# Moving two thirds of the adaLN modulation product from TensorE to GpSimd column sums

### What does this kernel compute?

```python
mod = (c @ w_ada + b_ada)[:, None, :]
sh_m, sc_m, gt_m, sh_f, sc_f, gt_f = jnp.split(mod, N_MOD, axis=-1)
h = rms_norm(x, g_norm_mix) * (1.0 + sc_m) + sh_m
proj = h @ w_in
# ... sliding-window attention y_a, indexer-selected attention y_b ...
up = jnp.einsum('bsnw,nwd->bsnd', branches, w_branch)
merged = jnp.sum(sigmoid(gate_logits) * up, axis=2)
x = x + gt_m * (merged @ w_out)
h2 = rms_norm(x, g_norm_ffn) * (1.0 + sc_f) + sh_f
# ... top-1 group, then top-2 of 8 experts: 32 experts of 3 x 2 MB of weights ...
return x + gt_f * y_ffn
```

### Which lines change?

The eight chunks of the second and last third are now cut by output columns: each holds all 1024 rows of 512 columns (`ada_columns`). GpSimd multiplies the eight 128x512 blocks of a chunk by the matching parts of `c`, one scalar per partition, and adds the eight blocks in three halving steps. TensorE then sums over the partitions by products with ones (`sum_columns`), at nearly the same places where it contracted a chunk before. VectorE adds the bias and writes the gate rows and the columns at once (`take_columns`), so the rows, their transposes and the gate row products fall away. Biases are loaded straight into the final tiles. A slot is free when TensorE has read the sums. The load of the expert piece into QK_HIGH no longer waits for the stores of the normalised rows.

```diff
--- before.py
+++ after.py
@@ -283,6 +283,10 @@
             return [(deep(i), w_ada[:, 2 * q:2 * q + 2, 2048 * m:2048 * (m + 1)])]
+        def ada_columns(i, j):
+            return [(wide(i), w_ada[:, :, 2 * D + 512 * j:2 * D + 512 * (j + 1)])]
         def inproj(i, c0, w=512):
             return [(wide(i, w), w_in[:, :, c0:c0 + w])]
@@ -294,13 +298,14 @@
         cA, cC, cB = 5, 6, 7
         cG = {(0, 0): 8, (1, 0): 9, (0, 1): 10, (1, 1): 11}
-        cM = {(0, q): q for q in range(4)} | {(1, q): 12 + q for q in range(4)}
-        cM |= {(2, 0): 16, (2, 1): 19, (2, 2): 20, (2, 3): 22}
+        cM = {(0, q): q for q in range(4)}
+        cK = dict(enumerate((12, 13, 14, 15, 16, 19, 20, 22)))
         cBr = {0: 17, 1: 18}
         cO = {1: 21, 0: 23}
         chunk_slot = [0, 1, 2, 3, 4, 0, 1, 2, 3, R1, 3, 1, 2, 2, 2, 2, 2, 3, 1, HT, QK_LOW, QK_HIGH, HT, 2]
         kv_dst = wide(cC).rearrange("p k (u n) -> p k u n", u=2)
         chunks = ({c: ada(c, m, q) for (m, q), c in cM.items()}
+                  | {c: ada_columns(c, j) for j, c in cK.items()}
                   | {4: inproj(4, 1536, 324), cA: inproj(cA, 0),
                      cC: [(kv_dst[:, :, 0], w_in[:, :, 512:768]), (kv_dst[:, :, 1], w_in[:, :, 1280:1536])],
                      cB: inproj(cB, 768)}
@@ -317,7 +322,9 @@
         ss_act, rstd_t, rstd_act, x_scaled = sem("ss_act"), sem("rstd_t"), sem("rstd_act"), sem("x_scaled")
         xt_pe, xt_act = sem("xt_pe"), sem("xt_act")
         ada_pe, ada_dve, adaT_pe, adaT_dve = sem("ada_pe"), sem("ada_dve"), sem("adaT_pe"), sem("adaT_dve")
-        gt_pe, gt_dve = sem("gt_pe"), sem("gt_dve")
+        columns_pool, columns_pe, columns_dve, pool_step = (sem("columns_pool"), sem("columns_pe"), sem("columns_dve"),
+                                                            sem("pool_step"))
+        gate_bias_in = sem("gate_bias_in")
         ang_dve, ang_act = sem("ang_dve"), sem("ang_act")
         zeros_pool = sem("zeros_pool")
         d_pe, d_act, d_rope, dT_pe, dT_act = sem("d_pe"), sem("d_act"), sem("d_rope"), sem("dT_pe"), sem("dT_act")
@@ -362,7 +369,7 @@
             arrivals[i] = (chunk_in[chunk_slot[i]], loaded[chunk_slot[i]])
-        through = {cM[m, q]: (ada_pe, 4 * m + q + 1) for m in range(3) for q in range(4)}
+        through = {cM[0, q]: (ada_pe, q + 1) for q in range(4)} | {c: (columns_pe, j + 1) for j, c in cK.items()}
         through |= {4: (d_pe, NB), cA: (pr_pe, 3 * NB - 2), cC: (pr_pe, 3 * NB - 1), cB: (pr_pe, 3 * NB)}
         through |= {cG[n, h]: (gate_pe, 8 * h + 4 * n + 4) for n in range(2) for h in range(2)}
         through |= {cBr[n]: (up_pe, 2 * KD - 1 + n) for n in range(2)}
@@ -373,7 +380,7 @@
         NSLOT = len(PIECE_SLOTS)
         left = {3: through[cBr[0]], 1: through[cBr[1]], 4: (merge_dve, KD // 2), 0: (merge_dve, KD),
-                LATE: (gt_pe, 3), HT: through[cM[2, 3]], QK_LOW: through[cM[2, 2]], QK_HIGH: through[cO[1]], 2: through[cO[0]]}
+                LATE: (columns_pe, 8), HT: through[cK[7]], QK_LOW: through[cK[6]], QK_HIGH: through[cO[1]], 2: through[cO[0]]}
         def piece(e, n):
@@ -404,7 +411,7 @@
-        ADA_AT = {0: (1, 0), 1: (1, 1), 2: (1, 2), 3: (1, 3), 7: (2, 0), 8: (2, 1)}
+        COLUMNS_AT = {0: 0, 1: 1, 2: 2, 3: 3, 7: 4, 8: 5}
@@ -464,8 +471,6 @@
                     sp.wait_ge(x1T_pe, 2 * NB)
                 else:
                     sp.wait_ge(*left[PIECE_SLOTS[i]])
-                    if PIECE_SLOTS[i] == QK_HIGH:
-                        sp.wait_ge(xn_stored, 16 * NB)
                 sp.dma_start(piece(e, n).rearrange("p (h n) -> p h n", h=2), src).then_inc(piece_in[i % NSLOT], 16)
             for e in range(NE):
@@ -484,6 +489,18 @@
         def _(pool):
             nc.gpsimd.memset(kz, 0.0).then_inc(zeros_pool, 1)
             nc.gpsimd.memset(ikz, 0.0).then_inc(zeros_pool, 1)
+            pool.wait_ge(cols_dve, 1)
+            for j, c in cK.items():
+                w = wide(c)
+                pool.wait_ge(*arrivals[c])
+                for k in range(KD):
+                    nc.gpsimd.tensor_scalar(w[:, k], w[:, k], cols24[:, 16 + k:17 + k], None, ALU.mult).then_inc(pool_step, 1)
+                pool.wait_ge(pool_step, 10 * j + 8)
+                nc.gpsimd.tensor_tensor(w[:, 0:4], w[:, 0:4], w[:, 4:8], ALU.add).then_inc(pool_step, 1)
+                pool.wait_ge(pool_step, 10 * j + 9)
+                nc.gpsimd.tensor_tensor(w[:, 0:2], w[:, 0:2], w[:, 2:4], ALU.add).then_inc(pool_step, 1)
+                pool.wait_ge(pool_step, 10 * j + 10)
+                nc.gpsimd.tensor_tensor(w[:, 0], w[:, 0], w[:, 1], ALU.add).then_inc(columns_pool, 1)
             pool.wait_ge(o_pe, 2 * NB)
             pool.wait_ge(x1_dve, NB)
             for u in range(2):
@@ -545,14 +562,9 @@
                 act.dma_start(rows16[8 * k:8 * k + 8, :], A[name][0].rearrange("(k p) -> k p", p=P)
                               ).then_inc(rows_in, 16)
             act.dma_start(rows_ffn, A["g_norm_ffn"][0].rearrange("(g n) -> g n", g=2)).then_inc(rows_in, 16)
-            ba = A["b_ada"].rearrange("o (m g n) -> o g m n", m=3, g=4)
-            def load_bias(m, n):
-                for g in range(4):
-                    act.dma_start(bias_ada[32 * g:32 * (g + 1), m:m + n], ba[:, g, m:m + n].broadcast_to([32, n, 512])
-                                  ).then_inc(bias_in if m == 0 else late_bias_in, 16)
-            load_bias(0, 1)
+            for g in range(4):
+                act.dma_start(bias_ada[32 * g:32 * (g + 1), 2], A["b_ada"][:, 512 * g:512 * (g + 1)].broadcast_to([32, 512])
+                              ).then_inc(bias_in, 16)
             act.dma_start(pos_i[:, :], A["positions"]).then_inc(pos_in, 16)
@@ -560,7 +572,11 @@
             for b in range(NB):
                 nc.scalar.activation(sq_junk[:, b], x_tok[:, b], ACT.Square, accum_out=st[:, 0, b:b + 1]).then_inc(ss_act, 1)
-            load_bias(1, 2)
+            act.dma_start(gt_m, A["b_ada"][:, 2 * D:3 * D].broadcast_to([P, D])).then_inc(gate_bias_in, 16)
+            for u in range(2):
+                act.dma_start(modT[:, 24 + 8 * u:32 + 8 * u].rearrange("p (g r) -> p g r", g=2),
+                              A["b_ada"][0, (3 + u) * D:(4 + u) * D].rearrange("(g p r) -> p g r", g=2, r=4)
+                              ).then_inc(late_bias_in, 16)
             act.dma_start(sinks[:, 0, :], A["sinks_a"].broadcast_to([P, HEADS])).then_inc(gains_in, 16)
             act.dma_start(late[:, 2560:3072],
                           A["head_gains"].broadcast_to([P, 8 * HD])).then_inc(gains_in, 16)
@@ -587,6 +603,10 @@
                                  ACT.Sin).then_inc(ang_act, 1)
+            for h in range(2):
+                act.dma_start(bias_ada[64 * h:64 * (h + 1), 2],
+                              A["b_ada"][:, 5 * D + 512 * h:5 * D + 512 * (h + 1)].broadcast_to([64, 512])
+                              ).then_inc(gate_bias_in, 16)
             for b in range(NB):
                 act.wait_ge(d_pe, b + 1)
                 nc.scalar.activation(rawd[:, b], bank[2 + b][:, 0:324], ACT.Copy).then_inc(d_act, 1)
@@ -824,30 +844,30 @@
             def modulation_columns(m, bk):
                 pe.wait_ge(ada_dve, m + 1)
-                if m == 0:
-                    tiles = mod[:, :].rearrange("p (j q) -> p j q", j=4)
-                else:
-                    tiles = mod[:, :].rearrange("p (q j) -> p j q", j=4)
+                tiles = mod[:, :].rearrange("p (j q) -> p j q", j=4)
                 for j in range(4):
                     last = transpose(bk[:, P * j:P * (j + 1)], tiles[:, j])
                 last.then_inc(adaT_pe, 1)
-            def mixer_gate_rows(h, bk):
-                if h == 0:
-                    pe.wait_ge(adaT_dve, 2)
+            def sum_columns(j):
+                c = cK[j]
+                sums = wide(c)[:, 0]
+                pe.wait_ge(columns_pool, j + 1)
+                if j:
+                    pe.wait_ge(columns_dve, j)
+                if j == 0:
+                    pe.wait_ge(gate_act, EARLY)
+                if j < 2:
+                    last = mm(bank[3][:, :], ones, sums, start=True, stop=True)
+                elif j < 6:
+                    for r in range(4):
+                        last = mm(bank[3][:, r:r + 1], sums.rearrange("p (q r) -> p r q", r=4)[:, r], ones[:, 0:1],
+                                  start=True, stop=True)
                 else:
-                    pe.wait_ge(gt_dve, 1)
-                mm(bk[:, :], ident[:, 32 * h:32 * h + 1].broadcast_to([P, P]), mod[:, :],
-                   start=True, stop=True).then_inc(gt_pe, 1)
-            def expert_gate_rows(bk):
-                pe.wait_ge(adaT_dve, 3)
-                for h in range(2):
-                    last = mm(bk[64 * h:64 * (h + 1), :], ident[:, 64 + 32 * h:65 + 32 * h].broadcast_to([P, 64]),
-                              mod[:, :], start=True, stop=True)
-                last.then_inc(gt_pe, 1)
+                    h = j - 6
```

(64 more changed lines are left out.)

### What does the profiler show before the change?

How to read it: one execution, slowest core, us unless ns; L and a number is a source line. 1 busy time by engine, 2 the same in 40 slices (tenths; PEclk the granted TensorE clock), 3 DMA queues, 4 the chain that set the end, 5 groups by cost and what they waited for, 6 DMA issues and landing times.

```text
span 1002.6 us, 10772 instructions
## 1 busy us (share of the span) xinstructions
PE 851.9 (85%) x4369; PEld 440.6 (44%) x4369; DVE 295.0 (29%) x832; ACT 194.2 (19%) x489; POOL 72.6 (7%) x57
## 2 busy tenths in 40 slices
PE   3699999999999989999858888888878787777774
PEld 2354444444444334445544444444444444444442
DVE  1314999822344522224521110111121101110110
ACT  4205111243344450021211100111111101100110
POOL 1000000000000000000021101111111011110101
PEclk9899999999999999999859999999989999999998
DMA  9940100612520760098459999999999999999993
GB/s 336 381 156 10 75 0 1 250 72 98 193 59 1 235 268 1 0 390 364 171 214 407 412 412 414 412 415 415 412 408 415 414 404 417 403 411 409 407 413 100
DMA packets 52635, 270.08 MB, mean 269 GB/s; under 512 B 6610, under 2 KB 9954, under 8 KB 24932
## 3 DMA queue, kind: packets, MB, share of 16 engines
q1 hardware_dynamic: 43104, 255.50, 63.6%
q0 software_dynamic: 6912, 8.41, 3.6%
q10 hardware_dynamic: 2564, 5.43, 1.4%
HBM read 265.11 MB, written 12.58 MB: 277 GB/s over the span
## 4 chain that ended last, share of the span: by engine, by line
PE 53%; DMA 30%; DVE 11%; ACT 3%; issue 2%; SPq 0%; POOL 0%; POOLq 0%; DVEq 0%; ACTq 0%
DMA ring<-in_w_expert_down 13%; PE bank L1135 11%; PE bank L904 8%; PE bank L1146 6%; PE bank L1002 6%; PE bank L1030 6%; DMA qk<-in_w_expert_down 5%; PE bank L794 4%; DMA late<-in_w_expert_down 3%; DMA r<-in_w_expert_down 3%; DMA ring<-in_w_ada 3%; PE bank L947 3%; DVE late L1302 3%; DVE top L1301 3%; PE bank L971 2%; PE bank L881 2%
## 5 line engine op out<-in xcount | busy, mean ns | idle before, releaser
L1135 PE MATMUL bank<-ring,scr 128*64 128x256 f32 x1056 | 121.1, 386 | 17.8 <-ACT scr L766 11.2
L1135 PEld LDWEIGHTS bank<-ring,scr 128*64 128x64 f32 x1056 | 75.4, 139 | 64.4 <-ACT scr L766 12.7
L904 PE MATMUL bank<-hT,ring 128*128 128x512 f32 x192 | 88.5, 594 | 2.1 <-ACT ring L637 2.1
L1611 DVE TENSOR_TENSOR scr<-bank,scr 128x256 f32<-128x256 f32 x32 | 13.6, 425 | 240.4 <-PE bank L1135 240.4
L881 PE MATMUL bank<-ring,hT 128*128 128x512 f32 x192 | 83.2, 593 | 0.7 <-ACT r L657 0.7
L794 PE MATMUL bank<-con,scr 128*128 128x128 f32 x368 | 60.3, 296 | 26.8 <-DVE scr L1611 19.1
L508 POOL DMA_INDIRECT out_y<-scr,row_i x32 | 49.9, 1558 | 410.4 <-DVE scr L1615 275.6
L794 PEld LDWEIGHTS bank<-con,scr 128*128 128x128 f32 x368 | 46.6, 176 | 69.4 <-issue 34.5
L1615 DVE SCALAR_TENSOR_TENSOR scr<-bank,weights_out,bias_ada 128x512 f32<-128x512 f32 x32 | 24.0, 751 | 165.3 <-PE bank L1146 165.3
L1146 PE MATMUL bank<-ring,scr 128*64 128x512 f32 x256 | 60.2, 612 | 12.5 <-DMA ring<-in_w_expert_down 7.7
L881 PEld LDWEIGHTS bank<-ring,hT 128*128 128x128 f32 x192 | 36.4, 190 | 46.7 <-issue 44.0
(11 more groups left out here) (224 smaller groups left out, 963.4 us busy)
## 6 DMA issues: line engine op xcount, KB each, us to landing
ring<-in_w_expert_gate SPq DMA_DIRECT2D x17, 2048.0 KB, 16.0
ring<-in_w_expert_up SPq DMA_DIRECT2D x16, 2048.0 KB, 15.9
ring<-in_w_expert_down SPq DMA_DIRECT2D x16, 2048.0 KB, 15.8
ring<-in_w_ada SPq DMA_DIRECT2D x9, 2048.0 KB, 15.3
qk<-in_w_expert_down SPq DMA_DIRECT2D x7, 2048.0 KB, 16.1
qk<-in_w_expert_gate SPq DMA_DIRECT2D x6, 2048.0 KB, 16.3
qk<-in_w_expert_up SPq DMA_DIRECT2D x6, 2048.0 KB, 15.4
ring<-in_w_in SPq DMA_DIRECT2D x5, 2048.0 KB, 16.0
```

Of the source, the lines that this page charges most:

```text
L904: last = mm(GATE_BANKS[u][:, :], wide(cG[n, half])[:, k, P * d:P * (d + 1)], hT[:, k], start=k == 0, stop=k == KD - 1)
L1135: last = mm(bank[2 + n][64 * h:64 * (h + 1), 0:256], xT[:, k, SLOTS * s:SLOTS * (s + 1)], w[:, k, 256 * h:256 * (h + 1)], start=k == 0, st ...
```

### What were the times without the change?

| | |
|---|---|
| median of three runs | 1003.83 us (1003.35 to 1004.99) |
| the profiled execution | 1004.42 us, span 1002.6 us |
| TensorE busy | 851.9 us, 85% of the span |
| TensorE busy, 190 to 284 us / 284 to 365 us / 365 to 427 us | 89.52 / 73.97 / 61.79 us |
| GpSimd busy, 190 to 427 us | 0 |
| DMA engines busy, 427 to 516 us / 516 to 730 us / 730 to 1002 us | 0.78 / 0.98 / 0.95 |
| DMA engines busy, 365 to 427 us | 0.05 |
| products L904, 128x512, from 194.67 us | 22 records in 9.61 us, two records to a float32 product |
| TensorE idle ahead of the transposes at 273.60 us and the gate rows at 293.00 and 314.13 us | 1.39, 0.88, 1.39 us |
| those transposes, and each gate row product | 0.75 us, 1.12 us |
| load of the chunk for contraction (2, 1), issue | 331.53 us |

### What was predicted before the run?

The prediction took TensorE to bound the kernel where the change acts: 32 us of stops for GpSimd's sums less 15 us of relief gave 17 us more, 1021 us, with 1003 to 1041 us eight times in ten.

### Faster or slower?

Run time went up by 6.6%.

The changed kernel takes 1071.13 us (median of four runs, 1068.86 to 1071.96) against 1003.59 us before: 67.5 us slower, a ratio of 1.0664 with a 95% interval of 1.0647 to 1.0681. The profiled execution took 1068.86 us, its span is 1067.1 us, against 1002.6 us before.

The account below looks back on a forecast made before the run.

Parts of the forecast that it names:

- TensorE bounds the attention stretch: From 190 to 284 us TensorE is busy 89.5 of 94 us; a shift ahead of the experts moves the end equally.
- TensorE is relieved of about 15 us: Eight contractions of 1.9 us become products of about 0.9 us, 8 us less; transposes, gate rows and stops save some 7.
- Each chunk of slot 2: Load, multiplication, additions and sum must finish before the slot's next load; TensorE stops about 12, 3 and 7 us.
- the round of slot 2: One chunk's cycle through slot 2, with 7.7 us for a lone load, takes some 22 us.
- GpSimd takes about 13 us a chunk: GpSimd's work per chunk: multiplication 3.8 us at the memory-write rate, additions 6.6 to 10 us, with waits about 13.
- The sixth sum: The sixth chunk's load is issued at 331.5 us; its sum comes some 10 us after TensorE's place at 349.7.
- The way to the other side: GpSimd needs only about 8 us a chunk, stops shrink to 10 us, kernel takes 999 us; chance of faster 0.14.

### Why was the prediction wrong?

The direction was right (slower), the size was not: 17 us were forecast and 67.5 measured, outside the range that ended at 1041 us.

- **TensorE bounds the attention stretch, and a shift there moves the end: right.** From the first attention scores to the branch projections the kernel lost 67.8 us, and the span ended 64.5 us later. The scores began 3.9 us earlier in this execution, and all behind the attention lost 0.6 us. Before, TensorE was busy 74.0 of the 81 us from 284 to 365 us, so not quite without a break as the forecast had it.
- **TensorE is relieved of about 15 us (contractions, transposes, gate rows, less the new sums): right as a total, but in part by luck.** With GpSimd's work cut to one addition of 1.3 us a chunk, the kernel took 989.35 us against 1004.73 of the kernel before on the same chip, 15.4 us less. Its trace shows 9.4 us of that where the forecast put all 15, in the attention and branch stretches, or 11.0 without the one stop of 1.6 us; the rest lies ahead of the attention scores (1.4 us) and behind the start of the output projection (3.1 us), where the forecast had no term. The sums for contractions gave about 4 us and not 8: a product with ones over a whole row of 512 took 1.02 us, near the 0.9 assumed, but the four one-column products of a chunk took 1.80 us together, twice that. Each writes one column, but takes 128x128 of the chunk's sums in as weights. The transposes, the gate rows and the stops ahead of them gave 8.4 us where 7 were assumed.
- **Each chunk of slot 2 (five of the eight pass through it) has to be loaded, worked on by GpSimd and summed before the next load starts, and TensorE stops for it: right, and this is the larger part of the cause.** TensorE waited 70.1 us for GpSimd's sums where 32 were forecast: 41.7 us ahead of the second to fourth sum, by the round of slot 2, 5.2 ahead of the first, and 23.2 at two of the three chunks in other slots.
- **GpSimd takes about 13 us a chunk: wrong, and this term made the miss.** It takes 20.7 us. The additions were 8.1 us, between the 6.6 and 10 us assumed. The eight multiplications were taken at the rate of a memory write, 0.93 ns an element and 3.8 us in all. They took 12.4 us, because one over 512 elements takes 1.57 us, 3.1 ns an element: more per element than the addition with two inputs. Taking the multiplications away, 12.4 us a chunk, brought the kernel from 1071 to 1014.92 us and the stops from 70.1 to 18.5 us. The round of slot 2 is 31 us instead of the 22 forecast, 7.7 us of it by GpSimd and the rest by a load and sum of 10.2 us where 7.7 us for the load and about 1 us for the sum were assumed. A round of 31 us less the 10.9, 19.7 and 16.1 us that lay between the old places gives stops of 20, 11 and 15 us at the second to fourth sum; 19.0, 9.7 and 13.0 were measured. Ahead of the first sum, which was thought to be free, TensorE stopped 5.2 us, since its chunk landed at 198.3 us and 20.7 us end at 219.2. The sixth sum stopped it 19.5 us where 10 were forecast: its chunk took 16.5 us to load and 21.3 us on GpSimd.
- **The clock was left out.** The forecast fell short by 50.5 us, and 38 of these are stops. Most of the rest lies in TensorE's own work between its stops. The attention and branch stretches, without the stops for GpSimd's sums, took 221.0 us in the changed kernel and 209.1 us with one addition a chunk, 12 us less. In the trace that work is slower behind a stop: after 19.0 us of standing still the granted clock was 0.50 from 251 to 256 us, and a sum that takes 1.02 us at the full clock took 2.08. With the stops filled by products of no use the clock stayed at 1.00 from 219 to 313 us and the sums came just as late, since load and GpSimd set the round. The kernel then took 1065.39 us, about 7 us less by the medians; its runs were 1062.4 us twice and 1068.5 us twice, so the size is rough. So about a tenth of the loss goes with the lower clock, and inside the round, where a stop takes the delay in, it costs nothing.
- **The way to the other side, 8 us a chunk and 999 us, foresaw too little.** With the multiplications left out GpSimd took 8.2 us a chunk, the stops were 18.5 us instead of 10, and the time was 1014.92 us. So even at 8 us a chunk the changed kernel was slower than the one before.

The Trainium skill, "GPSIMD Engine Reference", section 3.1, gives 4497 ns for a two-input add of 2048 float32; the trace agrees, with 4502 ns. The same page of the Trainium skill, section 4.1, "Engine selection", calls one-input work on GpSimd roughly line rate. For a multiplication by a scalar per partition the trace differs: 1567 ns for 512 elements, longer than the 1.26 us of an addition of 512. The measurement decides, and the sum has to be worked with it.

The main cause, then: GpSimd needs 20.7 us a chunk, five of the eight chunks pass through one slot, and TensorE, which works its list in order, asked for the sums at the places where it used to contract the chunks. The first four places are 11 to 20 us apart, while a sum was to be had only every 31 us. With GpSimd's work unchanged and the first seven sums asked for every 23 to 38 us, and the last behind the first two output projections, the stops fell from 70.1 to 0.7 us and the kernel took 996.28 us, less than the 1004.73 us of the kernel before on the same chip. So the loss came from the places at which TensorE's list asks for the sums, given GpSimd's speed. The same work on GpSimd with the places moved cost 7 us against one addition a chunk (989.35 us), and these 7 us were not traced to a cause.

### What carries over to other kernels?

When work moves to a slower engine whose result the critical engine needs, write down the round of the whole loop (load, work, read, slot free) and compare it with the distances between the places where the result is asked for: each shortfall is a stop of the critical engine. Price the moved operation from the same operation on that engine, or leave the range wide enough for several times the nearest row: here a memory write took 0.93 ns an element and a multiplication 3.1. And move the places of asking along with the work.

### What did the runs show of the hardware?

- A GpSimd multiplication by a scalar per partition takes 1554 to 1671 ns for 512 float32 in SBUF (the 40 of the five chunks in slot 2). Additions of 512, 1024 and 2048 took 1.26, 2.34 and 4.50 us: about 0.2 us and 2.1 ns an element.
- VectorE's scaling from SBUF to SBUF became slower in the changed kernel, where GpSimd works beside it, at all widths but 384. Its operations that read PSUM did not (482 and 483 ns for L1364 before and L1382 after, 128x256). The scaling before, and after, by shape:

```profile
L1386 DVE TENSOR_SCALAR scr<-scr,rsum 128x256 f32<-128x256 f32 x16 | 4.6, 349 | 0.1
```

```profile
L1404 DVE TENSOR_SCALAR scr<-scr,rsum 128x256 f32<-128x256 f32 x16 | 6.4, 464 | 0.1
L1404 DVE TENSOR_SCALAR scr<-scr,rsum 128x512 f32<-128x512 f32 x4 | 2.6, 715 | 0.0
```

  Over all shapes it is 3.4 us of VectorE time, 12.8 instead of 9.4 us. The Trainium skill, "SBUF — State Buffer", section "SBUF: two separate sides", tells of a port pair that VectorE and GpSimd share under an exclusive lock, for VectorE operations that use both ports or have two SBUF inputs; these rows are in keeping with it, and no run here tested the lock by itself.
- Four float32 products with 128x128 weights and one column took 1.80 us, a single one over 512 columns 1.02 us.
